# Hybrid encoder block: the first norm in five column groups with seven heads' key projections between them, 512-token streams, halos rebuilt on GpSimd

### What is the reference?

```python
mod = jnp.dot(jax.nn.silu(c), w_ada) + b_ada          # w_ada: 2048 x 12288
shift1, scale1, gate1, shift2, scale2, gate2 = jnp.split(mod[:, None, :], 6, axis=-1)
h = rms_norm(x, norm1_w) * (1.0 + scale1) + shift1
proj = jnp.dot(h, w_in)
qkv_dn, z_dn, beta_dn, a_dn, q_sw, kv_sw, gates = split_last(proj, IN_SIZES)
y_dn = deltanet_branch(...)     # centred depthwise conv of 5 taps + SiLU on q/k/v, gated delta rule, 8 heads of 128
y_sw = window_gqa_branch(...)   # banded attention, 8 query heads
merged = gate_dn * jnp.dot(y_dn, w_dn_proj) + gate_sw * jnp.dot(y_sw, w_swa_proj)
x = x + gate1 * jnp.dot(merged, w_out)
h = rms_norm(x, norm2_w) * (1.0 + scale2) + shift2
x = x + gate2 * jnp.dot(jnp.square(jax.nn.relu(jnp.dot(h, w_mlp_in))), w_mlp_out)
```

### What was edited?

- The sections of shift1 and scale1 are no longer loaded and summed whole. The 16 groups of 128 channels are taken in five column groups of 4, 4, 4, 2 and 2 (`FRONT_K`): a tile of 1 MB then holds four (or eight) blocks of 128 input rows for the group's 512 (or 256) columns, and VectorE adds them with four (or eight) operations on two alternating sums.
- When a group's shift and scale are known, its channels are scaled and split, and TensorE multiplies them with the key weights of seven heads, which seven banks of PSUM collect over all the groups. These weights are loaded as 8 tiles, each with 2 x 128 input rows of the seven heads.
- x is loaded ahead of the stream, in four parts on the same queue, and multiplied by 1/rms on GpSimd instead of VectorE.
- Streams of DeltaNet key and value tiles cover the 512 tokens without their halos, in one bank; GpSimd puts the halos together from the neighbouring blocks' columns by masks (`next_to`). The convolutions of the seven key tiles run between the splits of attention's weights.
- Seventeen DeltaNet tiles are left for the stage that had 24. Of the 56 other ada tiles, 6 (before: 3) follow attention's weights, 23 (30) DeltaNet's, 3 (3) a gate tile, and 24 (20) lie in the delta rule's pairs; two of the sums are made later.

```diff
+FRONT_K = ((0, 4), (4, 4), (8, 4), (12, 2), (14, 2))
+FRONT = [3 * h for h in range(7)]
+REST = [*(t for h in range(7) for t in (3 * h + 1, 3 * h + 2)), 22, 23, 21]
+DN_ORDER = FRONT + REST
+N_FRONT, N_REST = len(FRONT), len(REST)
...
-ADA_PAIR = 5
+ADA_PAIR = 6
 ADA_PAIRS = N_ADA - ADA_PAIR * HEADS // 2
-ADA_AFTER = {W_GATE + ROWS_PAIR // 4 * p + n: many for p in range(HEADS // 2) for n, many in ((2, 1), (3, 2), (4, 2))}
+ADA_AFTER = {W_GATE + ROWS_PAIR // 4 * p + n: many for p in range(HEADS // 2) for n, many in ((2, 1), (3, 2), (4, 2), (5, 1))}
+ADA_AFTER[W_SWQ - 1] = 1
+ADA_AFTER.update({W_SWQ + n: 1 for n in (1, 2, 3, 5, 7)})
+ADA_AFTER.update({W_DN + 2 + n: 1 + (n + 1) % 2 for n in range(N_REST - 2)})
+ADA_AFTER[W_GATE + 1] = 3
+
+
+FRONT_ADA = [(g, section, t) for g, (_, n) in enumerate(FRONT_K) for section in (1, 0) for t in range(n)]
...
-    plan = [("ada", n) for n in range(2 * KT)] + [("w", 0), ("w", 1)]
-    ada = 2 * KT
-    for w in range(2, N_W):
+    plan, ada = [], 0
+    for k0, n in FRONT_K:
+        for _ in range(2 * n):
+            plan.append(("ada", ada))
...
+        plan += [("w", (k0 + j) // 2) for j in range(0, n, 2)]
+    for w in range(W_SWKV, N_W):
         plan.append(("w", w))
-        many = 0
-        if w in (W_SWQ - 1, W_GATE + 1):
-            many = 3
-        elif W_DN <= w < W_Z:
-            many = 2 if (w - W_DN) % 3 == 0 and W_DN < w < W_DN + 19 else 1
-        elif w in ADA_AFTER:
-            many = ADA_AFTER[w]
-        for _ in range(many):
+        for _ in range(ADA_AFTER.get(w, 0)):
...
+    def all_places(t, k):
+
+        return t[:, k, :].rearrange("p (s n) -> p s n", n=PLACE)[:, :, HALO:HALO + P]
...
+        if w < W_SWKV:
+            heads = wstream[SRC_DN:SRC_DN + 3 * HEADS].rearrange("(h t) p c -> t p h c", t=3)
+            return heads[0][:, 0:N_FRONT, 2 * w * P:2 * (w + 1) * P]
...
+        for j in range(4):
+            sp.dma_start(xs[:, 4 * j:4 * j + 4, :], xT.rearrange("(k p) n -> p k n", p=P)[:, 4 * j:4 * j + 4, :]).then_inc(x_in[j], 16)
...
+                g, section, t = FRONT_ADA[i]
+                k0, many = FRONT_K[g]
+                rows = KT // many
+                m = KT * section + t * rows
+                src = adastream[m:m + rows].rearrange("m p c -> p m c")[:, :, k0 * P:(k0 + many) * P]
+                dst = dst.rearrange("p (m c) -> p m c", c=many * P)
...
+        for k in range(KT):
+            pool.tensor_tensor(xs[:, k, :], xs[:, k, :], rstd[:, :], ALU.mult).then_inc(x_scaled, 1)
...
+        def next_to(x):
+
+            pool.tensor_tensor(near_x[:, 0, :, :, :], x[:, :, P:P + HALO].unsqueeze(1).to_broadcast([P, BLOCKS, BLOCKS, HALO]), near[:, 0, :, :, :], ALU.mult)
+            pool.tensor_tensor(near_x[:, 1, :, :, :], x[:, :, HALO:2 * HALO].unsqueeze(1).to_broadcast([P, BLOCKS, BLOCKS, HALO]), near[:, 1, :, :, :], ALU.mult).then_inc(near_step, 1)
+            near_n[0] += 1
+            pool.wait_ge(near_step, near_n[0])
+            pool.tensor_tensor(near_2[:, :, :, :, :].rearrange("p e i j n -> p (e i) (j n)"), near_x[:, :, :, 0:2, :].rearrange("p e i j n -> p (e i) (j n)"),
+                               near_x[:, :, :, 2:4, :].rearrange("p e i j n -> p (e i) (j n)"), ALU.add).then_inc(near_step, 1)
+            near_n[0] += 1
+            pool.wait_ge(near_step, near_n[0])
+            pool.tensor_tensor(x[:, :, 0:HALO], near_2[:, 0, :, 0, :], near_2[:, 0, :, 1, :], ALU.add)
+            pool.tensor_tensor(x[:, :, PLACE - HALO:], near_2[:, 1, :, 0, :], near_2[:, 1, :, 1, :], ALU.add).then_inc(halo_cut, 1)
...
+        for g, (k0, many) in enumerate(FRONT_K):
+            act.wait_ge(gain_done, g + 1)
+            for k in range(k0, k0 + many):
+                act.wait_ge(x_scaled, k + 1)
+                if k >= 4:
+                    act.wait_ge(lo_made, k - 3)
+                act.activation(scaled[k % 4][:, :], xs[:, k, :], ACT.Identity, bias=mod[:, SH1 + k:SH1 + k + 1], scale=gain[:, 0, k:k + 1]).then_inc(scaled_done, 1)
+                act.wait_ge(scaled_done, k + 1)
+                act.activation(act_hi[:, k, :], scaled[k % 4][:, :], ACT.Copy).then_inc(hi_made, 1)
+                split_hi_piece(k)
...
+            x, src = xpad[xpad_of(n)], bank[dn_bank(n)]
+            if t % 3 == 2:
+                act.activation(x[:, 0, :], src[:, 0:PLACE], ACT.Copy).then_inc(dn_evac, 1)
+            else:
+                act.activation(x[:, :, HALO:HALO + P], src[:, :].rearrange("p (s n) -> p s n", n=P), ACT.Copy).then_inc(dn_evac, 1)
...
+        def ada_front(i):
+
+            g, section, t = FRONT_ADA[i]
+            pos, many = POS_ADA[i], FRONT_K[g][1]
+            rows, cols = KT // many, many * P
+            dve.wait_ge(raw_full[buffer(pos)], landed(pos))
+            if g >= 2 and section == 1 and t == 0:
+                dve.wait_ge(ada_summed, g - 1)
+            for m in range(rows):
+                row = t * rows + m
+                acc, src = front_sum(g, section, row % 2), raw[buffer(pos)][:, m * cols:(m + 1) * cols]
+                if row < 2:
+                    dve.tensor_scalar(acc, src, csilu[:, row:row + 1], None, ALU.mult).then_inc(ada_chain, 1)
+                else:
+                    dve.wait_ge(ada_chain, steps[0] - 1)
+                    dve.scalar_tensor_tensor(out=acc, in0=src, scalar=csilu[:, row:row + 1], in1=acc, op0=ALU.mult, op1=ALU.add).then_inc(ada_chain, 1)
+                steps[0] += 1
+
+        def front_finish(g):
+
+            k0, many = FRONT_K[g]
+            shift, scale = slice(SH1 + k0, SH1 + k0 + many), slice(SC1 + k0, SC1 + k0 + many)
+            dve.wait_ge(ada_summed, g + 1)
+            dve.tensor_tensor(mod[:, shift], bank[7][:, shift], par[:, BADA + SH1 + k0:BADA + SH1 + k0 + many], ALU.add)
+            dve.tensor_tensor(mod[:, scale], bank[7][:, scale], par[:, BADA + SC1 + k0:BADA + SC1 + k0 + many], ALU.add).then_inc(mod_done, 1)
+            dve.wait_ge(mod_done, g + 1)
+            dve.scalar_tensor_tensor(out=gain[:, 0, k0:k0 + many], in0=mod[:, scale], scalar=1.0, in1=par[:, N1W + k0:N1W + k0 + many], op0=ALU.add, op1=ALU.mult).then_inc(gain_done, 1)
+
+        tile = 0
+        for tile in range(2 * FRONT_K[0][1]):
+            ada_front(tile)
+        tile += 1
+        for g, (k0, many) in enumerate(FRONT_K):
+            front_finish(g)
+            following = tile + 2 * FRONT_K[g + 1][1] if g + 1 < len(FRONT_K) else tile
+            for k in range(k0, k0 + many):
+                dve.wait_ge(hi_made, k + 1)
+                dve.tensor_tensor(act_lo[:, k, :], scaled[k % 4][:, :], act_hi[:, k, :].bitcast(FP32), ALU.subtract).then_inc(lo_made, 1)
+                split_lo_piece(k)
+                if tile < following:
+                    ada_front(tile)
+                    tile += 1
+            while tile < following:
+                ada_front(tile)
+                tile += 1
+        cursor[0] = POS_W[W_SWKV]
...
+        stream_to(W_SWKV)
+        convolve(0, W_SWKV + 1)
+        stream_to(W_SWKV + 1)
+        convolve(1, W_SWKV + 2)
+        convolve(2, W_SWKV + 2)
+        stream_to(W_SWKV + 2)
+        convolve(3, W_SWKV + 3)
+        stream_to(W_SWKV + 3)
...
-                if lvl < LEVELS - 1:
-                    ada_half(ADA_PAIRS + ADA_PAIR * p + lvl - 1, 0)
-                    ada_half(ADA_PAIRS + ADA_PAIR * p + lvl - 1, 1)
-                if (p, lvl) == (2, 4):
-                    ada_finish(4)
+                ada_half(ADA_PAIRS + ADA_PAIR * p + lvl - 1, 0)
+                ada_half(ADA_PAIRS + ADA_PAIR * p + lvl - 1, 1)
...
+        def front_ada_sum(g):
+
+            k0, many = FRONT_K[g]
+            pe.wait_ge(ada_chain, FRONT_STEPS * (g + 1))
+            if g:
+                pe.wait_ge(mod_done, g)
+            for section in range(2):
+                for j in range(many):
+                    at = KT * section + k0 + j
+                    for odd in range(2):
+                        last = pe.matmul(bank[7][:, at:at + 1], part(front_sum(g, section, odd), j), ones[:, 0:1], start=odd == 0, stop=odd == 1)
+            last.then_inc(ada_summed, 1)
+
+        def front_product(k, n, first, last):
+
+            b, at = k % 4, slice(n * P, (n + 1) * P)
+            return three(bank[dn_bank(n)][:, :], w_hi[b][:, at], w_lo[b][:, at], all_places(act_hi, k), all_places(act_lo, k), first, last)
+
+        front_ada_sum(0)
+        for g, (k0, many) in enumerate(FRONT_K[:-1]):
+            for k in range(k0, k0 + many):
+                if k == k0 + many - 1:
+                    front_ada_sum(g + 1)
+                pe.wait_ge(lo_made, k + 1)
+                pe.wait_ge(lo_done, k + 1)
+                for n in range(N_FRONT):
+                    end = front_product(k, n, k == 0, False)
+                end.then_inc(piece_used, 1)
+        pe.wait_ge(lo_made, KT)
+        pe.wait_ge(lo_done, KT)
+        for n in range(N_FRONT - 1):
+            front_product(KT - 2, n, False, False)
```

(161 more changed lines are left out.)

272 lines of the change are left out of this document (145 added, 127 removed).

### What did one profiled run look like?

The page is one execution under the profiler, slowest core; times in us unless marked ns, Lnnn a source line. Parts: engine busy times, 40 slices in busy tenths (PEclk is TensorE's granted clock), DMA queues, the critical chain, the costliest instruction groups (busy, mean ns, idle before and its releaser), DMA issues.

```text
span 1310.6 us, 16414 instructions; the slowest of 8 cores (1289.9 to 1310.6 us)
## 1 busy us (share of the span) xinstructions
PE 1120.3 (85%) x6486; PEld 972.4 (74%) x6486; DVE 982.7 (75%) x1151; ACT 712.2 (54%) x1037; POOL 179.1 (14%) x192
## 2 busy tenths in 40 slices
PE   0522999999999987998898888989996999999995
PEld 0322789999999976887786877868775777777774
DVE  3578658898777758766767767877977889888884
ACT  0301845554345456445455455547767677777773
POOL 0000000242011111421421420610000000000000
PEclk9955899999899986787799998999998999999998
DMA  9999495898678789264254253368998899999992
GB/s 284 339 327 341 158 298 191 248 276 279 204 238 268 233 261 307 79 219 139 97 212 149 100 219 129 143 222 250 345 347 297 276 344 347 333 346 343 333 348 105
DMA packets 47324, 326.80 MB, mean 249 GB/s; under 512 B 5632, under 2 KB 5632, under 8 KB 9744
## 3 DMA queue, kind: packets, MB, share of 16 engines
q1 hardware_dynamic: 42192, 306.59, 69.8%
q0 software_dynamic: 5056, 19.17, 4.7%
HBM read 320.50 MB, written 5.24 MB: 249 GB/s over the span
## 4 chain that ended last, share of the span: by engine, by line
PE 57%; DVE 21%; DMA 10%; ACT 7%; issue 5%; SPq 0%; POOL 0%; DVEq 0%; ACTq 0%; POOLq 0%
PE bank L1330 14%; PE bank L1332 13%; PE bank L1331 13%; DVE w_lo L911 8%; DVE ada_acc L889 5%; DMA raw<-in_adastream_dram 5%; ACT w_hi L509 4%; PE bank L1605 3%; DMA raw<-in_wstream_dram 3%; PE bank L1611 3%; PE bank L1361 2%; DMA raw_late<-in_wstream_dram 2%; PE bank L1589 2%; ACT scaled L536 1%; DVE amat L1139 1%
## 5 line engine op out<-in xcount | busy, mean ns | idle before, releaser
L911 DVE TENSOR_TENSOR w_lo<-raw,w_hi 128x1024 fp32r<-128x1024 f32 x284 | 343.9, 1245 | 85.9 <-ACT w_hi L509 83.1
L509 ACT ACTIVATE w_hi<-raw 128x1024 fp32r<-128x1024 f32 x284 | 290.2, 1055 | 136.7 <-DMA raw<-in_wstream_dram 91.7
L1330 PE MATMUL bank<-w_hi,h_hi 128*128 128x512 f32 x416 | 184.9, 445 | 21.4 <-DVE w_lo L911 16.4
L1330 PE MATMUL bank<-act_hi,w_hi 128*128 128x264 f32 (+1 forms) x640 | 186.2, 291 | 0.0
L1332 PE MATMUL bank<-act_lo,w_hi 128*128 128x264 f32 (+1 forms) x640 | 182.8, 286 | 0.0
L1331 PE MATMUL bank<-act_hi,w_lo 128*128 128x264 f32 (+1 forms) x640 | 182.6, 285 | 0.0
L1332 PE MATMUL bank<-w_lo,h_hi 128*128 128x512 f32 x416 | 172.4, 414 | 0.0
L1331 PE MATMUL bank<-w_hi,h_lo 128*128 128x512 f32 x416 | 172.3, 414 | 0.0
L889 DVE SCALAR_TENSOR_TENSOR ada_acc<-raw,csilu,ada_acc 128x2048 f32<-128x2048 f32 x63 | 148.0, 2348 | 29.6 <-DMA raw<-in_adastream_dram 28.5
L484 POOL TENSOR_TENSOR a_lvl<-amat,joins 128x384 f32<-128x384 f32 (+1 forms) x72 | 106.3, 1492 | 166.5 <-DVE amat L1151 95.9
L1331 PEld LDWEIGHTS bank<-act_hi,w_lo 128*128 128x128 f32 x640 | 123.8, 193 | 0.9
(11 more groups left out here) (298 smaller groups left out, 2035.4 us busy)
## 6 DMA issues: line engine op xcount, KB each, us to landing
raw<-in_wstream_dram SPq DMA_DIRECT2D x128, 1024.0 KB, 9.5
raw<-in_adastream_dram SPq DMA_DIRECT2D x80, 1024.0 KB, 8.1
raw_acc<-in_wstream_dram SPq DMA_DIRECT2D x22, 1024.0 KB, 16.0
raw_late<-in_wstream_dram SPq DMA_DIRECT2D x22, 1024.0 KB, 17.4
raw<-in_mostream_dram SPq DMA_DIRECT2D x14, 1024.0 KB, 13.6
raw_acc<-in_mostream_dram SPq DMA_DIRECT2D x10, 1024.0 KB, 14.8
raw<-in_adalast_dram SPq DMA_DIRECT2D x8, 1024.0 KB, 5.5
raw_late<-in_mostream_dram SPq DMA_DIRECT2D x8, 1024.0 KB, 14.3
```

The costliest lines, as they stand in the source:

```text
L509: act.activation(w_hi[q % 4][:, :], raw[buffer(pos)][:, half * PIECE:(half + 1) * PIECE], ACT.Copy).then_inc(hi_done, 1)
L911: dve.tensor_tensor(w_lo[q % 4][:, :], raw[buffer(POS_W[w])][:, half * PIECE:(half + 1) * PIECE], w_hi[q % 4][:, :].bitcast(FP32), ALU.sub ...
L1330: pe.matmul(out, a_hi, b_hi, start=first, stop=False)
```

### How fast was the old version?

| | before |
|---|---|
| time, median of 3 runs | 1360.08 us (1356.87 to 1363.69) |
| span of the profiled execution (slowest core) | 1310.6 us |
| spans of the eight cores | 1289.9 to 1310.6 us |
| TensorE busy | 1120.3 us, 85% |
| VectorE busy | 982.7 us, 75% |
| ScalarE busy | 712.2 us, 54% |
| GpSimd busy | 179.1 us, 14% |
| read from memory by the profiled core | 320.50 MB, 249 GB/s over the span |

### What happened to the run time?

The kernel now needs 4.6% more time.

The changed kernel takes 1421.37 us (1417.46 to 1424.64, 4 runs) where the kernel before takes 1358.47 us (4 runs): a ratio of 1.046, 95% interval 1.0435 to 1.0485. It is 63 us slower; a gain of 42 us was forecast. In some executions the cores of one half of the chip ran at a lower clock and took some per cent longer: ratios and intervals leave these out, the medians and ranges of times do not.

A forecast was written before the change was run, and what follows sets the result against it. The prediction took DMA loading to bound the opening and TensorE the DeltaNet projections. Its terms, 84 + 3 - 28 - 10 - 5 = 44 us saved, led to a forecast of 1318 us, between 1292 and 1345 us.

The forecast's parts named there:

- The opening streams 45.6 MB at 320 to 348 GB/s, so the front ends at 162 us, 28 us later than attention's projections began: Opening: 33.6 MB conditioning, 7.3 MB weights, 4.7 MB x and parameters stream in 131 to 143 us; 28 us lost.
- 10 us of VectorE's extra taps and tiles show: Behind the front: 28 extra VectorE taps (21 us) and three conditioning tiles, 28 us in all, 10 us showing.
- 84 us of key tiles leave the DeltaNet stage, and VectorE stays just behind TensorE: DeltaNet projections: 672 matmuls of 0.125 us leave, saving 84 us; per head VectorE loses 7.7 us, TensorE 12.
- the 84 + 3 of the forecast: DeltaNet stage: 84 us saved by moving seven key tiles out, plus about 3 us from fused streams.
- The fused streams of 512 tokens give about 3 us: DeltaNet projections: nine full tiles become 48 matmuls of 512 columns, 12.0 to 11.7 us each; about 3 us saved.
- Two more conditioning halves per pair cost 5 us: Four pairs: two more halves each, 3.43 us together, make 14 us, a third on the path: 5 us lost.
- If each group takes 45 us the front ends near 215 us and the time is about 1370 us: Front: 1 and 2 KB runs slow DMA, VectorE leaves waits, TensorE's clock falls; about 1370 us; any slower outcome 0.07.

### Why was the prediction wrong?

The main cause of the outcome is that the opening got about 100 us longer, where 28 had been reckoned, and the DeltaNet stage, which was to pay for it, got only 41 us shorter, where 87 had been reckoned, because TensorE waited 43.2 us there for softmax probabilities. Against a repeated profile of the kernel before, attention's second query evacuation moved from 213 to 316 us (+102 before rounding), the stage from there to the last DeltaNet SiLU went from 275 to 234 us (-41), and what follows is worth 0 to 8 us: some 61 to 69 us, where 63 were measured. (What follows took 858 us, and 858 us too in the kernel before with only the streams changed. On cores with a like clock of 0.88 over it, it was 860 us against 852 to 860. The repeated profile's 832 us were at 1.00 in the last stage.) The whole stall of the stage and a third of the opening's loss are an order of work in which one engine holds what another waits for.

- *The opening streams 45.6 MB at 320 to 348 GB/s, so the front ends at 162 us, 28 us later than attention's projections began*: this is the step that failed. (The front is the norm in column groups together with the key products of seven heads.) The front ended and attention's projections began at 235 us, 100 us later than in the kernel before (135 us). The sum took the rate of a stage that did nothing but load and gave it to a stage in which the loads wait for buffers. The loads ran at 224 GB/s over the first 118 us and at 189 GB/s between 70 and 200 us, because the weight tiles kept two of the four buffers until their group's channels came. With the weight pieces split one group ahead (and the column sums behind the last product) the rate was 257 GB/s in that stretch, a group of four took 34 us where it had 49, and the front ended at 202 us; the kernel was at 1.028 of before, not 1.046. With the same tiles loaded as whole 8 KB rows nothing clear changed (1.047, 1.0366 to 1.0579; the front ended at 231 us), so the narrow rows are not the reason.
- The other 67 us of the opening stay even then, where 28 had been reckoned. In the traces two losses stand out for which the sum had no term. The first group's column sums (TensorE's sums of the conditioning products over the partitions) begin only at 63 us, after VectorE and GpSimd have slowed one another (below; an estimate from the timelines is up to 16 us). The steps to the last two groups, of two channels each, take 28.6 and 18.4 us, because TensorE works through the channels of one group before it sums the columns of the next, and the DMA engines stop meanwhile. No run took these apart, so how the 39 us above the forecast divide stays open.
- *10 us of VectorE's extra taps and tiles show*: from attention's first key/value product to the second query evacuation it was 81 us, and 78 before. At most 3 us showed there.
- *84 us of key tiles leave the DeltaNet stage, and VectorE stays just behind TensorE*: the first half was near the mark, the second was not, and this is the second step that failed. With the key tile gone only the query tile, some 6 us of matmuls, lies between a head's scores and the transposes that need its probabilities, and VectorE comes to them behind a convolution, two weight splits and up to two conditioning tiles. In the changed kernel TensorE waited 43.2 us in seven places, each up to 11.2 us. With the transposes one tile later the stage took 188 us and the kernel went from 1.046 to 1.0086 of before. These 188 us are 87 less than in the repeated profile of before, the 84 + 3 of the forecast, but at a granted clock of 0.96 against 0.87; against the first profile of before (263 us, at 0.96) they are 75 us less. With both edits together it was 194 us against 280 us in the kernel before with only the streams changed, 86 us at 0.85 against 0.83. So the 87 us hold in size, and their exact meeting is luck. The prediction compared the busy times of two engines, and a stage with a handshake per head is set by distance, not by sums.
- *The fused streams of 512 tokens give about 3 us*: put alone into the kernel before they gave a ratio of 0.9981 (0.9962 to 0.9999), 2 us. Right.
- *Two more conditioning halves per pair cost 5 us*: the stretch behind the last SiLU went from 832 us in the repeated profile of before to 836 us with the transposes later and to 844 us with the weights split early, and from 858 us with only the streams changed to 866 us with both orders mended. Near it, and not isolated, as the clocks differ.
- *If each group takes 45 us the front ends near 215 us and the time is about 1370 us*: this was the way to the other side, and it is nearly what the front did (49 us a group of four, its end at 235 us). Its first reason, the narrow rows, was not the cause; any slower outcome was given a chance of 0.07, and its price missed the stalled heads.

With both edits together (weights split one group ahead, transposes one tile later) the same design took 0.9899 of the time before (0.9859 to 0.9938). So the two orders of work are what made it slower and not faster; without them the gain is about 14 us, a third of the forecast, and most of the rest of the miss is the longer front (67 us where 28 had been reckoned).

### What carries over to other kernels?

A load rate measured where a ring of buffers is emptied at once does not hold where some entries wait for a later stage: walk the ring in order and ask for every entry what frees it. When work is taken out of a stage, look at what it lay between: each producer and consumer pair that it kept apart is now closer by its length, and an engine that was 81% busy can become the wait without being the limit. Split or convert early whatever does not depend on the late result, so that only the dependent part stands behind it.

### What did the runs show of the hardware?

VectorE and GpSimd slowed one another in the first group. The timelines of VectorE and of GpSimd in the changed kernel (start us, us, operation and count):

```profile
30.96 2.74 DVE L1118 SCALAR_TENSOR_TENSOR front_acc<-raw,csilu,front_acc 128x512 f32<-128x512 f32 x4 [0.52 <-DMA raw<-in_adastream_dram]
33.89 6.61 DVE L1118 SCALAR_TENSOR_TENSOR front_acc<-raw,csilu,front_acc 128x512 f32<-128x512 f32 x4 [0.19 <-DMA raw<-in_adastream_dram]
40.42 2.94 DVE L1115 TENSOR_SCALAR front_acc<-raw,csilu 128x512 f32<-128x512 f32 x2
43.29 19.75 DVE L1118 SCALAR_TENSOR_TENSOR front_acc<-raw,csilu,front_acc 128x512 f32<-128x512 f32 x14
...
122.90 0.87 DVE L1115 TENSOR_SCALAR front_acc<-raw,csilu 128x512 f32<-128x512 f32 x2
```

```profile
33.08 26.75 POOL L516 TENSOR_TENSOR xs<-xs,rstd 128x528 f32<-128x528 f32 x16 [25.26 <-ACT rstd L651]
```

The same operation took 0.69 us alone (2.74 / 4), 1.65 us right after GpSimd's sixteen products began (6.61 / 4) and 1.41 us over the fourteen of which ten ran beside them. An operation with one large input slowed too: 1.47 us (2.94 / 2) beside GpSimd and 0.44 us (0.87 / 2) without it. The Trainium skill (SBUF — State Buffer, section "SBUF: two separate sides") says that VectorE and GpSimd share a pair of SBUF ports as an exclusive lock, which a VectorE operation with two SBUF inputs and a GpSimd operation that reads SBUF each hold for the whole instruction. The trace agrees as far as it goes: GpSimd's products took 1.67 us each (26.75 / 16) and VectorE's 1.65, one for one, as engines in turn would. Added up over these rows VectorE lost some 16 us, an estimate from the times with and without GpSimd. In the kernel before VectorE did the sixteen products itself at 0.70 us each, 11.2 us in all. Moving the scaling by 1/rms to GpSimd was thus no relief for VectorE. No run took this apart.

In the last stage (1100 to 1300 us) TensorE has hardly a pause in any of the kernels. On the slowest core it ran at a granted clock of 0.81 or 0.82 in three profiles (changed, both orders mended, 512-token streams alone), at 0.89 and 0.94 in two (transposes later, whole rows) and at 0.99 or 1.00 in three (before, twice, and weights split early). From the last SiLU to the end it took 858 to 866 us in the first three, 836 and 837 us in the next two and 830 to 844 us in the last three. The kernel before with only the streams changed is among the first three, and the kernel before itself had 0.84 to 0.86 over whole executions on one chip and 0.85 to 0.94 on another, so the changed order is not what brings it on. The Trainium skill (TensorE: Matmul & The Clock Gate, section "Seeing it yourself") describes a peak-current limiter that takes a whole die, four of the eight cores, to 13/16 of 2.4 GHz, which is 0.81. The value agrees. The rest does not always: in the repeated profile of the kernel before all eight cores read 0.99 or 1.00 in this stage, and in the changed kernel's profile the four cores of one die read 0.82, 0.82, 0.86 and 0.85.
